# Start of a two-layer hybrid decoder kernel: the order of the first loads, and the place of the second rotary table

### What does this kernel compute?

```python
def rms_norm(x, g, eps=EPS):
    xf = x.astype(jnp.float32)
    y = xf * lax.rsqrt(jnp.mean(xf * xf, axis=-1, keepdims=True) + eps)
    return (y * g.astype(jnp.float32)).astype(x.dtype)

def rope_tables(positions, dim):
    inv = ROPE_THETA ** (-(jnp.arange(0, dim, 2, dtype=jnp.float32) / dim))
    ang = positions.astype(jnp.float32)[..., None] * inv
    return jnp.cos(ang), jnp.sin(ang)

# reference()
cos_a, sin_a = rope_tables(positions, HEAD_DIM)          # 64
cos_d, sin_d = rope_tables(positions, DIFF_QK_DIM)       # 32
for i in range(DEPTH):                                   # 2 layers
    h = rms_norm(x, pre_mix_norm[i])
    z = h @ w_in[i]
    z_a, z_b, z_c, z_d = jnp.split(z, [3 * GW, 5 * GW, 7 * GW], axis=-1)
    # A: MoBA attention with rotary (table a); B: gMLP spatial gating;
    # C: convolution of width 31; D: differential attention with rotary (table d)
    y = jnp.concatenate([out_a, out_b, out_c, out_d], axis=-1) @ w_out[i]
    x = x + rms_norm(y, post_mix_norm[i])
    # then x = x + rms_norm(GatedConvFFN(rms_norm(x)))
    # then x = x + sigmoid(rms_norm(x) @ W_g) * (p[i] @ W_p)
```

### What does the change do?

Four things move at the start of layer 0, and no instruction's work is altered:

- SyncE's queue begins with the first two of the four pieces of the first x tile; the frequency table `cf` and the positions `posi` follow, then the other two pieces.
- GpSimd's queue starts with `cmat` and one weight block. Blocks 1 and 2 are started when the second piece of x has landed, blocks 3 to 7 when the fourth has landed and the zero fills are done.
- DVE makes the first table as before.
- DVE makes the second table after the copy of V of the first tile.

```diff
@@ dve_token
             if kind == "vp":
                 dve_vcopy(e, l, *a)
+                if (l, *a) == (0, "a", 0, 0):
+                    dve_tables(e, 1)
@@ vector_program
             dve_tables(e, 0)
-            dve_tables(e, 1)
             e.wait_ge(*ld_p.at())
@@ pool_token
             if kind == "lam":
+                if l == 0:
+                    e.wait_ge(*ld_xst[0][1].at(0))
+                    for i in range(1, 3):
+                        pool_half(e, l, i)
                 pool_zeros(e, l)
                 if l == 0:
+                    e.wait_ge(*ld_xst[0][3].at(0))
                     for i in range(3, 8):
                         pool_half(e, l, i)
@@ gpsimd_program
             e.dma_start(out=cmat, in_=cmat_d[:, :]).then_inc(*ld_c.tick16("c"))
-            for i in range(3):
-                pool_half(e, 0, i)
+            pool_half(e, 0, 0)
@@ sync_program
-            e.dma_start(out=posi, in_=pos_d[0:1, :].broadcast_to([128, SEQ])).then_inc(*ld_pos.tick16())
-            e.dma_start(out=cf, in_=cf_d[:, :]).then_inc(*ld_f.tick16())
             for t in range(NT):
                 if t >= 2:
                     e.wait_ge(*nout.at(0, "x", t - 2, 7))
                 for c in range(4):
+                    if t == 0 and c == 2:
+                        e.dma_start(out=cf, in_=cf_d[:, :]).then_inc(*ld_f.tick16())
+                        e.dma_start(out=posi, in_=pos_d[0:1, :].broadcast_to([128, SEQ])).then_inc(*ld_pos.tick16())
                     e.dma_start(out=xst[t % 2][:, 2 * c:2 * c + 2, :]...
```

### What does the profiler show before the change?

How to read it: one execution, slowest core, us unless ns; L and a number is a source line. 1 busy time by engine, 2 the same in 40 slices (tenths; PEclk the granted TensorE clock), 3 DMA queues, 4 the chain that set the end, 5 groups by cost and what they waited for, 6 DMA issues and landing times.

```text
span 2345.7 us, 40628 instructions; the slowest of 8 cores (2329.1 to 2345.7 us)
## 1 busy us (share of the span) xinstructions
PE 2141.6 (91%) x11344; PEld 996.2 (42%) x11344; DVE 1405.3 (60%) x2121; ACT 1424.8 (61%) x2238; POOL 964.3 (41%) x979
## 2 busy tenths in 40 slices
PE   5989888889999999999889898888899999999998
PEld 2544434434344444444345454444344444444443
DVE  5665526563875837565676663455457677374746
ACT  5757676886654627363454777678867465373623
POOL 4542313244662606262616433124366363161623
PEclk9999999999999999999999999999999999999999
DMA  8434543722263454443643345264214544444426
GB/s 200 116 57 77 86 55 57 119 73 82 98 186 128 136 172 139 146 142 116 155 134 60 66 86 86 41 98 89 93 37 147 174 142 150 161 137 143 144 84 193
DMA packets 68674, 270.12 MB, mean 115 GB/s; under 512 B 8336, under 2 KB 10128, under 8 KB 64816
## 3 DMA queue, kind: packets, MB, share of 16 engines
q1 hardware_dynamic: 55456, 210.30, 27.3%
q0 software_dynamic: 13008, 57.22, 16.4%
HBM read 305.83 MB, written 57.67 MB: 155 GB/s over the span
## 4 chain that ended last, share of the span: by engine, by line
PE 61%; issue 11%; ACT 9%; POOL 8%; DVE 7%; DMA 2%; ACTq 0%; POOLq 0%; DVEq 0%; SPq 0%
PE psp L1095 13%; PE psp L1105 11%; PE psp L906 6%; PE psp L925 5%; PE psp L843 4%; PE psp L975 4%; PE psp L1084 4%; POOL yt L1869 4%; POOL fT L1882 3%; PE psp L828 3%; PE psp L1116 3%; ACT P L1188 2%; PE psp L865 2%; DVE tap L1703 2%; DVE hT_sb L1689 1%
## 5 line engine op out<-in xcount | busy, mean ns | idle before, releaser
L1095 PE MATMUL psp<-hT_sb,wups 128*128 128x512 bf16 x2816 | 629.9, 380 | 20.4 <-DVE tap L1705 15.0
L1188 ACT ACTIVATE P<-psp 128x1024 bf16<-128x1024 f32 x480 | 416.1, 892 | 145.4 <-PE psp L906 70.0
L1095 PEld LDWEIGHTS psp<-hT_sb,wups 128*128 128x128 bf16 x2816 | 270.8, 98 | 364.4 <-issue 50.2
L1105 PE MATMUL psp<-fT,wdns 128*128 128x512 bf16 x1408 | 316.2, 380 | 9.6 <-DMA wdns<-wdn_s 6.1
L1703 DVE SCALAR_TENSOR_TENSOR tap<-psp,pv_sb,tap 128x511 f32<-128x511 f32 x352 | 262.6, 746 | 78.7 <-ACT tap L1403 66.8
L1403 ACT ACTIVATE tap<-psp,pv_sb 128x512 f32<-128x512 f32 x352 | 268.9, 775 | 36.6 <-PE psp L1095 34.1
L1705 DVE SCALAR_TENSOR_TENSOR tap<-psp,pv_sb,tap 128x510 f32<-128x510 f32 x352 | 263.5, 749 | 38.4 <-DVE tap L1703 2.3
L1329 ACT ACTIVATE sq<-psp 128x512 bf16<-128x512 f32 x128 | 76.3, 596 | 291.7 <-PE psp L1105 256.5
L1882 POOL TENSOR_TENSOR fT<-tap 128x512 bf16<-128x512 f32 x176 | 226.1, 1286 | 54.4 <-ACT tap L1408 51.6
L1695 DVE TENSOR_SCALAR yt<-psp,pv_sb 128x512 f32<-128x512 f32 x96 | 72.0, 750 | 276.1 <-ACT sq L1329 276.1
L1869 POOL TENSOR_TENSOR yt<-yt,rsY 128x512 f32<-128x512 f32 x128 | 170.3, 1336 | 116.5 <-ACT rsY L1334 116.5
(11 more groups left out here) (187 smaller groups left out, 3110.7 us busy)
## 6 DMA issues: line engine op xcount, KB each, us to landing
wups<-wup_s SPq DMA_DIRECT2D x176, 512.0 KB, 3.5
wdns<-wdn_s SPq DMA_DIRECT2D x64, 704.0 KB, 4.2
wup_s<-w_up POOLq DMA_DIRECT2D x44, 512.0 KB, 8.3
wgs<-wgt_s SPq DMA_DIRECT2D x32, 512.0 KB, 4.7
wdn_s<-w_down POOLq DMA_DIRECT2D x16, 704.0 KB, 12.3
ws<-w_in POOLq DMA_DIRECT2D x40, 256.0 KB, 6.5
xst<-xT SPq DMA_DIRECT2D x16, 512.0 KB, 12.1
x<-xT SPq DMA_DIRECT2D x4, 2048.0 KB, 9.6
```

The source lines that it names most:

```text
L1095: i = e.matmul(pair[:, gi, :], lhsT=wups[n % 3][:, kc, gi, :], rhs=hT[:, kc, sl(t)], start=kc == 0, stop=kc == 7)
L1105: i = e.matmul(bank, lhsT=wdns[n % 2][:, j, :], rhs=fT[:, j, :], start=j == 0, stop=j == NJ - 1)
L1188: e.activation(out=p_slot(st)[:, :, c0:512], in_=PS.of("s", l, *st)[:, :, c0:512], func=AF.Exp, scale=0.125 if st[0] == "a" else DSCALE).t ...
```

### What were the times without the change?

| What | Value |
|---|---|
| time of the kernel, the run used for comparison | 2345.54 |
| time of the profiled execution | 2347.24 |
| its span on the slowest core (the others 2329.1 to 2340.8) | 2345.7 |
| PE busy in the span | 2141.6 (91%) |
| ACT busy | 1424.8 (61%) |
| DVE busy | 1405.3 (60%) |
| POOL busy | 964.3 (41%) |
| PE busy from 0 to 28.5 us | 4.42 |
| DMA engines' share of busy time from 0 to 28.5 us | 0.92 |
| DVE, first table, starts | 8.82 |
| first norm's last piece of x is there | 24.25 |
| first normed chunk is begun (DVE) | 27.66 |
| first projection matmul | 28.55 |

### Did it help?

The kernel needs nearly the same time, 0.19% more.

| | before | after |
|---|---|---|
| median time, us (42 and 43 executions) | 2345.57 | 2350.98 |
| lowest, us | 2341.08 | 2345.46 |
| ratio after to before, 95% interval | | 1.0019 (1.0013 to 1.0025) |
| time of the profiled execution, us | 2347.24 | 2346.83 |

What follows compares the result with a forecast made beforehand. The prediction took the kernel as bound by its loads until 24.25 us, then by a nearly always busy PE; minus 2.1 and plus 0.7 gave minus 1.4 us, to 2344 us, range 2334 to 2356.

Steps and rivals of the forecast that it cites:

- load term: Start of layer 0: 0.32 MB fewer weight blocks ahead of the first x tile's last piece, landing near 22 us, minus 2.1 us.
- table term: Second table on DVE before the second tile's norm: pushes it back about 1.6 us, perhaps 0.7 us reaching PE.
- late weight blocks: Rival at the gMLP's matmuls: blocks 3 and 4 take 24 us to land, wait some 6 us, 2351 us; no chance given.
- the prediction's premise: After 24.25 us PE is nearly always busy, so the start's gain or loss is carried to the end nearly whole.
- reordering x before the positions: SyncE's queue: brings nothing at the first tile's end, since all four pieces are needed and positions precede the last two.

Runs made afterwards that it cites:

- the table split: Whole change, but the second table's cast and subtraction follow the second norm; first norm to attention 104.36 us on the four full-clock cores, 1.9 more than before.

### Why was the prediction wrong on the direction?

The prediction was 2344 us, a gain of 1.4 us, as the sum of a load term (minus 2.1) and a table term (plus 0.7). The measured ratio is 1.0019 (1.0013 to 1.0025), a loss of 4.5 us, to 2350.0 us. That this lies inside the predicted range of 2334 to 2356 us says little for the mechanism, as the range was several times wider than the terms. That it lies near the 2351 us that the prediction gave for late weight blocks is chance, since no such wait came.

**The main cause is the second rotary table's new place on DVE.** It stands almost directly ahead of the second x tile's norm, which DVE writes in eight chunks, and PE's projection reads them one by one. With the loads alone in their new order and the table left at the start, the whole time was 0.9986 (0.9969 to 1.0003) of before, so the changed kernel's loss is not there without the table's move. With the table alone moved, the way from the first norm to the first score matmul of the attention grew from 102.45 to 105.95 us in the median of eight cores; with the loads alone it was 102.24 us. The whole time of the kernel with the table alone moved, 1.0010 (0.9989 to 1.0031), decides nothing. With the table's instructions done three times at that place, the first score matmul came 10.2 us later than in the changed kernel, and the time rose to 1.0067 (1.0040 to 1.0095). There ACT's first gMLP activation waited for the table too, but it was done before PE's wait for the norm ended. What is put there arrives at the end. So the prediction's premise, that what the start gains or loses is carried to the end nearly whole, held.

**The step that failed: the table "reaches PE" with 0.7 us.** The prediction took 5.0 us for the table and 6.2 us for the norm behind it, as they were in the kernel before, where other work ran beside them, and set them against an idle time of DVE of 3.39 us. At full clock the table cost 3.5 us instead, by the way from the first norm to the first score matmul with the table alone moved. Two parts were mis-sized:

- The late start. The table took 6.4 us at the new place, because its multiplication and cast ran while POOL added the rotated k: they took 1.80 and 2.11 us, against 1.29 and 1.23 in the table's old place, and again 1.29 and 1.23 when they were repeated at the new place with POOL idle. The norm began 2.8 us later on the profiled core, not 1.6. With POOL's additions of q held until the norm was done, 1.5 us of the delay remained at the attention.
- The collision, which the prediction did not have at all. The rotation of q now comes behind the table, so POOL's two additions of q both run inside the norm; in the kernel before, where the norm began at 43.97 us, only the second of them reached into it. First POOL's row of the kernel before, then the changed kernel's timeline in a narrow window, where the norm began at 46.79 us; the DVE line is the norm's second and third chunk together:

```profile
42.34 2.67 POOL L1778 TENSOR_TENSOR Qa<-t 64x512 bf16<-64x512 f32 x2 [0.27 <-POOL Kaug L1778]
```

```profile
47.45 3.43 DVE L1423 SCALAR_TENSOR_TENSOR hT_sb<-xst,pv_sb,rsX 128x512 bf16<-128x512 f32 x2
48.80 1.53 POOL L1779 TENSOR_TENSOR Qa<-t 64x512 bf16<-64x512 f32 x1
```

Two chunks take 3.43 us; undisturbed, eight take 5.39, or 0.67 each. With those additions held until the norm was done, the norm took 5.38 us and 2.0 of the 3.5 us were gone.

The Trainium skill, on its page "SBUF — State Buffer", section "Who interferes with whom", states that a DVE instruction with two SBUF inputs contends with a GpSimd instruction that reads SBUF. The trace agrees that the two contend: the norm reads x and 1/rms from SBUF, POOL's addition two float32 tiles. The same section of the Trainium skill calls the port pair that DVE and GpSimd share an exclusive lock. The trace does not look like one instruction waiting for the whole of the other: each of the two chunks was held up by about 1.0 us, less than an addition's length, and the additions themselves grew, from 1.27 us to 1.53 and more.

**The clock, a part that nobody counted.** In the kernel before no core's granted clock fell below 1.00 up to 128 us; in the changed kernel it fell on all eight, on five of them in the stretch in which PE waited chunk by chunk. On the slowest core of the changed kernel, windows of 2 us show it (length; busy time of PE, PEld, DVE, ACT, POOL; granted clock; DMA share; GB/s). PE was busy 0.69 and then 1.14 us, and the granted clock behind that was 0.50, the lower level of 1.2 GHz:

```profile
50.00:52.00 2.00, 0.69 (x2) 0.19 (x2) 2.00 (x3) 0.21 (x1) 0.33 (x1) 1.00 0.00 0
52.00:54.00 2.00, 1.14 (x4) 0.29 (x3) 2.00 (x4) 0.00 (x0) 0.00 (x0) 0.95 0.00 0
54.00:56.00 2.00, 1.85 (x6) 0.62 (x6) 1.69 (x8) 0.60 (x1) 0.00 (x0) 0.50 0.00 0
```

The same view from 46 to 62 us, of one core before, then of two cores after:

```profile
46.00:62.00 16.00, 15.28 (x140) 9.35 (x138) 10.08 (x21) 10.63 (x18) 5.05 (x4) 1.00 0.60 190
```

```profile
46.00:62.00 16.00, 12.55 (x92) 6.31 (x91) 12.11 (x21) 7.73 (x13) 6.63 (x5) 1.00 0.42 118
...
46.00:62.00 16.00, 12.78 (x73) 5.56 (x71) 11.71 (x20) 6.66 (x13) 5.27 (x5) 0.89 0.53 161
```

The first of the two after still has the clock's full level of 2.4 GHz there and falls to 0.91 in the stretch from 110 to 128 us; the second has a mean of 0.89 in this stretch, so it was a part of it at the lower level of 1.2 GHz. PE was busy 15.28 of 16 us before, and 12.55 and 12.78 us after, nearly alike, with the clock fallen on one of the two. In the kernel with the table alone moved, the two cores with such a fall took 107.63 and 107.88 us from the first norm to the attention, the six others 105.86 to 105.96, so such a fall costs about 1.7 us. That completes the sum to the attention: 3.5 and 1.7 are 5.2 us, less the 0.9 by which the first norm began earlier is 4.3 us. Whether the 1.7 us lasts to the end is not shown: later on the clock falls in both kernels (mean over the whole span 0.984 to 0.990 before, 0.985 to 0.993 after), and an early fall may stand in for a later one. Nor was it settled what sets it off. The full change had it on eight cores and the table alone on two. The kernel with POOL's additions held and the one with the table split had it on four each, and the loads alone, without any such waits, on one, all of these only from 94 us on.

**The load term, minus 2.1, had the right sign and was too large.** It held that fewer weight blocks ahead of the last piece free DMA time. In the median of the cores the last piece was squared 0.7 us earlier and the first norm began 0.9 us earlier, and these are good to some tenths only: the same medians differ by 0.3 and 0.5 us between the kernel before and the one with the table alone moved, which have the same loads. The DMA view of the changed kernel, 0 to 24.5 us (queue: packets, MB, share of the DMA engines' time):

```profile
q1 hardware_dynamic: 1156, 4.29, 65.3%
q0 software_dynamic: 577, 0.99, 26.6%
```

The weights' queue (q0) moved 0.99 MB; before it was 1.28 MB and 34.4%. So far it was as forecast. But the freed time was valued by that queue's own share, 34.4% for 1.28 MB. By the rate of both queues together it is less: 0.29 MB at the 239 GB/s that the two moved from 4 to 24.2 us are 1.2 us, an estimate. Why 0.7 us came of it and not 1.2 is not shown. Holding back the second x tile as well squared the last piece at 22.47 instead of 23.11 us, which is within the scatter of kernels with the same loads (22.35 to 23.50). That reordering x before the positions gains nothing at the tile's end was not tested by itself; the positions' 1 MB still lay ahead of the last two pieces, and the loads as a whole brought no more than this.

The Trainium skill, on its page "DMA: Bandwidth & Descriptors", section "Queues, rings and completion order", states that each DMA engine takes turns between the queues, packet by packet. The case agrees so far that neither queue shut the other out in the first 24.5 us, in which they moved 4.29 and 0.99 MB; the turns themselves stand in no row.

**The rival named in the prediction did not come.** It said that weight blocks that come too late make PE wait at the gMLP's first group. The blocks were started at 24.67 us, and that group ran at 42.33 us without a wait (42.41 in the kernel before).

### What carries over to other kernels?

An idle gap on an engine is worth what is left of it after the instructions that move with the insertion: ask what work of a second engine is released later by it, and what that work then runs beside. A duration read where the neighbour engine is quiet can be too short for a place where it is not: here the table took 5.0 and 6.4 us. When all engines' busy times stay the same and the effect is below the scatter of the runs, compare marks of one stage on all cores, and multiply the suspected cost until the total time shows it.

### What was not expected of the hardware?

- DVE and POOL hold each other up strongly in instructions that both read SBUF: a norm chunk of 0.67 us took 1.7 us beside a POOL addition, and that addition 1.53 us instead of 1.27. A DVE cast of 128x2048 went from 1.23 to 2.11 us beside such additions, and was back at 1.23 when repeated with POOL idle.
- With waits of 0.3 to 1.1 us between single matmuls, the granted clock from 46 to 62 us was 0.89 on five of eight cores and 1.00 on three; in the kernel before, without the waits, it was 1.00 on all eight. With the second x tile's loads held back and the same waits, it was 0.89 on all eight. With the table three times, PE stood idle for 8.53 us and the clock of that stretch was 0.65 to 0.73.
